# The last two output tiles of each stage computed sequence by sequence, with the layer norm's order rebuilt around them, and the last gated head's order on VectorE

## The edit

Both of the last two output tiles are computed in halves, now in this order: tile 6 of the first sequence, tile 7 of the first (its low-weight products last), tile 6 of the second, tile 7 of the second. Mean and variance of the first sequence are taken after the fourth block of tile 6 of the second. The four norm matmuls of the second sequence move into the next stage's first pair, at its blocks 4, 6 and 7 and after its low parts. VectorE, ScalarE and GpSimd follow: the second sequence's adds, sums and squares lie between the scaling operations of the first, its subtractions come after the low parts of the first, and `variance` is asked for in the middle of the subtractions. The weight split for the next stage's first slot on GpSimd comes after its centring, where the stage is a mixer, and some weight slots of a stage after a mixer have other homes. In the last gated head, the rope of q comes after the first operation of the previous head's output, and the other three operations of that output come after the last level; the wait for that output moves from TensorE to ScalarE.

```diff
--- before.py
+++ after.py
@@ -46,7 +46,7 @@
 SUB_POOL = (4, 5, 6, 7)
 LOW_DVE = (4, 7)
 LOW_POOL = tuple(k for k in range(KD) if k not in LOW_DVE)
-YN = KD + 1
+YN, QN, SN = KD + 2, KD + 1, KD - 1
 PAD = 3
 ROWS = 3 * 32 + NH
 
@@ -429,14 +429,16 @@
 
             return Slot(n0, 0, 2, j, OUT2_HOME if where and j == 2 else where)
 
-        FIRST_HOME = tuple((raw[:, p, :], (wh[:, 0, :], hi_c[:, 2 * T:4 * T])[p], wl[:, p, :]) for p in range(2))
+        FIRST_HOME = tuple((raw[:, p, :], hi_c[:, 2 * p * T:2 * (p + 1) * T], wl[:, p, :]) for p in range(2))
+
+        THIRD_FOURTH = ((src_c, hi_c[:, 4 * T:], low_c), (src_c[:, 2 * T:], hi_c[:, 2 * T:], low_c[:, 4 * T:]))
 
         def ffn_slot(n0, f):
 
             if f < 2:
                 where = FIRST_HOME if n0 in after_mixers else None
             else:
-                where = home(0, 2) if f < 4 else home(8, 10) if f < OUT0 else OUT_HOME
+                where = THIRD_FOURTH if f < 4 and n0 in after_mixers else home(0, 2) if f < 4 else home(8, 10) if f < OUT0 else OUT_HOME
             return Slot(n0, f // 2, 2, f % 2, where)
 
         THIRD_HOME = ((raw[:, 0, :], hi_c[:, 0:2 * T], hi_c[:, 2 * T:4 * T]),)
@@ -634,9 +636,8 @@
                         lo(kt, Slot(n0, i, 2, j, where))
                 lo(kt, Slot(n0, n // 2 - 1, 2, 1, where))
                 if last:
-                    if ln is not None:
-                        pool.wait_ge(sq_done, KD * ln + KD - 2)
                     if where:
+                        pool.wait_ge(sq_done, QN * ln + KD - 2)
                         pool.wait_ge(lo_done, Slot(n0, n // 2 - 1, 2, 1).n + 3)
                     lo(last, Slot(n0, n // 2 - 1, 2, 2))
 
...
@@ -686,12 +687,15 @@
                             lo(KD, Slot(n0, i, 2, j))
                     for j in range(EV_SLOTS - 2, EV_SLOTS + 1):
                         lo(KD, Slot(n0, 0, 2, j))
-                    los(KD, KD, n0 + EV_SLOTS, KD if more else 0, ln=st)
+                    los(KD, KD, n0 + EV_SLOTS, 0)
                 else:
                     los(OD_SLOTS, KD, n0, KD, begun=True)
-                    los(KD, KD, n0 + OD_SLOTS, KD if more else 0, ln=st)
+                    los(KD, KD, n0 + OD_SLOTS, 0)
 
                 centre(st)
+                if more and kind != "ffn":
+                    pool.wait_ge(w_used, stages[st + 1][1] + 1)
+                    lo(KD, next_slot(st, 0))
                 if more:
                     first = int(kind != "ffn")
                     low_of_x(st + 1, 0, LOW_POOL[:first])
@@ -800,6 +804,8 @@
                     mul(1, 0, wl, xh, k)
                 for k in (1, 2, 3, 5, 6):
                     low(0, k)
+                if rest:
+                    rest[KD]()
                 if between:
                     between[0]()
                 for k in LOW_DVE:
@@ -1069,16 +1075,23 @@
                 with pe.Fori(2, last) as i:
                     tiles(i)
 
-                pe.wait_ge(y_done, YN * ln + KD - 1)
-                proj(4, kt, Slot(n0, last, 2, 0, where), rh(False), rl)
-
-                def half(q, first, end):
-
-                    sl = Slot(n0, last, 2, 1, where)
-                    out = ps[:, 5 - q, part(q)]
+                def operands(b, q, k):
+
+                    sl = Slot(n0, last, 2, b, where)
+                    w_h, w_l = (w[:, k * P:k * P + P] for w in (sl.wh, sl.wl))
+                    return w_h, w_l, rh(False)(k)[:, part(q)], rl(k)[:, part(q)]
+
+                def high_here(b):
+                    pe.wait_ge(hi_done, Slot(n0, last, 2, b, where).n + 3)
+
+                def low_here(b):
+                    pe.wait_ge(lo_done, Slot(n0, last, 2, b, where).n + 3)
+
+                def half(b, q, bank, first, end):
+
+                    out = ps[:, bank, part(q)]
                     for k in range(first, end):
-                        w_h, w_l = (w[:, k * P:k * P + P] for w in (sl.wh, sl.wl))
-                        y_h, y_l = rh(False)(k)[:, part(q)], rl(k)[:, part(q)]
+                        w_h, w_l, y_h, y_l = operands(b, q, k)
                         pe.matmul(out, w_h, y_h, start=k == 0, stop=False)
                         pe.matmul(out, w_l, y_h, start=False, stop=False)
                         mm = pe.matmul(out, w_h, y_l, start=False, stop=k == kt - 1)
@@ -1089,32 +1102,47 @@
 
                 S, Q, sq, x7 = lt[:, 0, :], lt[:, 1, :], lt[:, 2, :], x[:, KD - 1, :]
 
+                def sum_of(q):
+                    pe.wait_ge(sum_done, SN * ln + KD - 2 + q)
+                    sums(q, MEAN_BANK, S, True)
+
+                def squares_of(q):
+                    pe.wait_ge(sq_done, QN * ln + KD - 2 + 2 * q)
+                    sums(q, VAR_BANK, Q, True)
+
                 def mean(q):
-                    pe.wait_ge(y_done, YN * ln + KD + 2 + q)
+                    pe.wait_ge(y_done, YN * ln + KD + 2 + 2 * q)
                     sums(q, MEAN_BANK, x7, False).then_inc(mean_mm, 1)
 
                 def variance(q):
-                    pe.wait_ge(sq_done, KD * ln + KD - 1 + q)
+                    pe.wait_ge(sq_done, QN * ln + KD - 1 + 2 * q)
                     sums(q, VAR_BANK, sq, False).then_inc(var_mm, 1)
 
+                pe.wait_ge(y_done, YN * ln + KD - 1)
+                high_here(0)
+                low_here(0)
+                half(0, 0, 0, 0, kt).then_inc(half_mm, 1)
+                high_here(1)
+                out = ps[:, 1, part(0)]
+                for k in range(kt):
+                    w_h, _, y_h, y_l = operands(1, 0, k)
+                    pe.matmul(out, w_h, y_h, start=k == 0, stop=False)
+                    pe.matmul(out, w_h, y_l, start=False, stop=False)
+                sum_of(0)
+                squares_of(0)
+                low_here(1)
+                for k in range(kt):
+                    _, w_l, y_h, _ = operands(1, 0, k)
+                    mm = pe.matmul(out, w_l, y_h, start=False, stop=k == kt - 1)
+                mm.then_inc(half_mm, 1)
+                half(0, 1, 4, 0, 4)
+                mean(0)
+                variance(0)
+                half(0, 1, 4, 4, kt).then_inc(w_used, 1)
                 pe.wait_ge(y_done, YN * ln + KD)
-                sl = Slot(n0, last, 2, 1, where)
-                pe.wait_ge(hi_done, sl.n + 3)
-                pe.wait_ge(lo_done, sl.n + 3)
-                half(0, 0, kt).then_inc(half_mm, 1)
-                pe.wait_ge(y_done, YN * ln + KD + 1)
-                half(1, 0, 2)
-                pe.wait_ge(sum_done, (KD - 2) * (ln + 1))
-                sums(0, MEAN_BANK, S, True)
-                mean(0)
-                half(1, 2, 4)
-                pe.wait_ge(sq_done, KD * ln + KD - 2)
-                sums(0, VAR_BANK, Q, True)
-                variance(0)
-                half(1, 4, kt).then_inc(w_used, 1)
-                sums(1, MEAN_BANK, S, True)
-                sums(1, VAR_BANK, Q, True)
-                return {0: lambda: mean(1), 1: lambda: variance(1)}
+                half(1, 1, 5, 0, kt).then_inc(w_used, 1)
+                return {KD - 4: lambda: sum_of(1), KD - 2: lambda: squares_of(1), KD - 1: lambda: mean(1),
+                        KD: lambda: variance(1)}
 
             def head_var(c, bank, src):
                 pe.wait_ge(rsq_done, c + 1)
@@ -1424,7 +1452,8 @@
                         of_x(0, sl(od_ret(0, 0)), (0, 3))
                     pe.wait_ge(a_off, h + 1)
                     pe.wait_ge(a_pred, LEVELS * h + LEVELS)
-                    pe.wait_ge(mix_done, MIX_EVEN + h)
+                    if h < HG - 1:
+                        pe.wait_ge(mix_done, MIX_EVEN + h)
                     for q in range(SEQS):
                         for tb in range(SB):
                             for sb_ in range(SB):
...
@@ -1710,10 +1739,15 @@
                 split(kt, Slot(n0, KD // 2 - 1, 2, 1, where))
                 squares(KD - 3)
                 if nxt:
-                    split(KD, next_slot(ln, 0))
-                squares(KD - 2)
+                    split(KD, next_slot(ln, 0), next_slot(ln, 0).n)
+                half_square(ln, 0)
                 if nxt:
-                    split(KD, next_slot(ln, 1), next_slot(ln, 1).n)
+                    split(KD, next_slot(ln, 1), next_slot(ln, 0).n)
+
+            def half_square(ln, q):
+                act.wait_ge(y_done, YN * ln + KD + 1 + 2 * q)
+                act.wait_ge(sq_done, QN * ln + KD - 3 + 2 * q)
+                act.activation(lt[:, 2, part(q)], x[:, KD - 2, part(q)], ACT.Square).then_inc(mix_sq, 1)
 
             def layer_norm(ln):
                 more = ln < len(stages) - 1
@@ -1729,7 +1763,8 @@
 
                 def last(q):
 
-                    act.wait_ge(y_done, YN * ln + KD + 2 + q)
+                    act.wait_ge(y_done, YN * ln + KD + 2 + 2 * q)
+                    act.wait_ge(sq_done, QN * ln + KD - 2 + 2 * q)
                     act.activation(lt[:, 2, part(q)], x[:, KD - 1, part(q)], ACT.Square).then_inc(sq_done, 1)
 
                 def log(q):
...
```

(114 more changed lines are left out.)

## What the kernel has to compute

```python
D_MODEL, D_FF, SEQ, DEC_SEQ, DEPTH = 1024, 2816, 256, 256, 2
def layer_norm(x, g, b):
    mu = jnp.mean(x, axis=-1, keepdims=True)
    var = jnp.mean(jnp.square(x - mu), axis=-1, keepdims=True)
    return (x - mu) * lax.rsqrt(var + LN_EPS) * g + b
def swiglu_ffn(x, w_in, w_out):
    gate, up = jnp.split(x @ w_in, 2, axis=-1)
    return (jax.nn.silu(gate) * up) @ w_out
# layer l:
#   x <- LN(alpha*x + 0.5*swiglu_ffn_a(x))
#   x <- LN(alpha*x + mixer_l(x))     # l = 0: mLSTM and RG-LRU; l = 1: gated heads (HGRN2), then retention
#   x <- LN(alpha*x + 0.5*swiglu_ffn_b(x))
def odd_mixer(x, w_in, w_out, lb, hg_norm_g, ret_norm_g, cos, sin):
    q_c, f_f, f_b, i_c, g_c, q_r, k_r, v_r, g_r = _split(x @ w_in, ODD_SIZES)
    y_c = hgrn2_mixer(q_c, f_f, f_b, i_c, g_c, lb, hg_norm_g)          # 8 heads of 128
    y_r = retention_mixer(q_r, k_r, v_r, g_r, cos, sin, ret_norm_g)    # rope on q and k, 4 heads of 256
    return jnp.concatenate([y_c, y_r], axis=-1) @ w_out
```

## The kernel as it stood

| what | value |
|---|---|
| median of 3 runs | 2374.23 us (2373.80 to 2378.65) |
| the profiled execution | 2374.71 us, span in the trace 2372.9 us |
| granted TensorE clock, mean | 0.998 |
| TensorE matmul busy | 2342.7 us, 99% of the span |
| VectorE busy | 1704.2 us, 72% |
| ScalarE busy | 1157.2 us, 49% |
| GpSimd busy | 593.7 us, 25% |
| chain that ended last | TensorE 87%, VectorE 9%, ScalarE 2% |

### Its profile

The page is one execution under the profiler, slowest core; times in us unless marked ns, Lnnn a source line. Parts: engine busy times, 40 slices in busy tenths (PEclk is TensorE's granted clock), DMA queues, the critical chain, the costliest instruction groups (busy, mean ns, idle before and its releaser), DMA issues.

```text
span 2372.9 us, 40263 instructions
## 1 busy us (share of the span) xinstructions
PE 2342.7 (99%) x15948; PEld 2056.6 (87%) x15948; DVE 1704.2 (72%) x2228; ACT 1157.2 (49%) x1664; POOL 593.7 (25%) x310
## 2 busy tenths in 40 slices
PE   9999999999999999999999999999999999999998
PEld 8989987777789989989989988888887888998997
DVE  7818768998779728669728675798887547962857
ACT  5525537885446525535525434555554334542543
POOL 2040044001241030140030144334333334013013
PEclk9999999999999999999999999999999999999999
DMA  5333232222123233323233322222222222323332
GB/s 171 101 108 102 87 113 78 81 85 72 59 84 110 90 103 107 97 90 107 91 104 113 101 91 82 79 81 81 81 79 64 72 80 89 107 92 109 110 99 73
DMA packets 64720, 220.98 MB, mean 93 GB/s; under 512 B 11066, under 2 KB 15674, under 8 KB 64414
## 3 DMA queue, kind: packets, MB, share of 16 engines
q1 hardware_dynamic: 64542, 218.47, 29.4%
HBM read 216.35 MB, written 2.10 MB: 92 GB/s over the span
## 4 chain that ended last, share of the span: by engine, by line
PE 87%; DVE 9%; ACT 2%; issue 1%; POOL 1%; DMA 1%; SPq 0%; ACTq 0%; DVEq 0%
PE ps L735 13%; PE ps L737 13%; PE ps L736 13%; PE ps L921 11%; PE ps L920 11%; PE ps L919 11%; PE ps L717 3%; PE ps L718 3%; PE ps L723 2%; DVE sb_x L2430 1%; PE ps L1374 1%; DVE sb_x L2422 1%; DVE sb_x L2434 1%; PE ps L1432 1%; PE ps L1459 1%
## 5 line engine op out<-in xcount | busy, mean ns | idle before, releaser
L621 POOL TENSOR_TENSOR sb_low<-sb_src,sb_hi 128x1408 fp32r<-128x1408 f32 x60 | 194.5, 3242 | 1086.9 <-ACT sb_hi L1550 1086.9
L621 POOL TENSOR_TENSOR sb_wl<-sb_raw,sb_wh 128x1024 fp32r<-128x1024 f32 x114 | 286.6, 2515 | 523.8 <-ACT sb_wh L1550 500.0
L2239 DVE TENSOR_TENSOR sb_low<-sb_src,sb_hi 128x1024 fp32r<-128x1024 f32 (+1 forms) x304 | 329.5, 1091 | 72.0 <-ACT sb_hi L1614 62.9
L1614 ACT ACTIVATE sb_hi<-sb_src 128x1024 fp32r<-128x1024 f32 (+1 forms) x304 | 286.0, 946 | 186.3 <-PE ps L921 100.7
L919 PE MATMUL ps<-sb_tt,sb_hi 128*128 128x256 f32 x1216 | 344.1, 283 | 0.0
L920 PE MATMUL ps<-sb_tt,sb_low 128*128 128x256 f32 x1216 | 344.1, 283 | 0.0
L921 PE MATMUL ps<-sb_tt,sb_hi 128*128 128x256 f32 x1216 | 344.1, 283 | 0.0
L1550 ACT ACTIVATE sb_wh<-sb_raw 128x1024 fp32r<-128x1024 f32 x139 | 147.0, 1058 | 253.1 <-PE ps L737 222.2
L921 PE MATMUL ps<-sb_xl,sb_hi 128*128 128x256 f32 x912 | 258.1, 283 | 0.0
L920 PE MATMUL ps<-sb_xh,sb_low 128*128 128x256 f32 x912 | 258.1, 283 | 0.0
L919 PE MATMUL ps<-sb_xh,sb_hi 128*128 128x256 f32 x912 | 258.1, 283 | 0.0
(11 more groups left out here) (419 smaller groups left out, 5120.7 us busy)
## 6 DMA issues: line engine op xcount, KB each, us to landing
sb_src<-w_s SPq DMA_DIRECT2D x76, 768.0 KB, 4.3
sb_src<-w_out SPq DMA_DIRECT2D x64, 704.0 KB, 4.1
sb_raw<-w_od SPq DMA_DIRECT2D x80, 512.0 KB, 3.6
sb_raw<-w_ev SPq DMA_DIRECT2D x40, 512.0 KB, 3.7
sb_src<-w_s SPq DMA_DIRECT2D x76, 256.0 KB, 2.9
sb_src<-w_in SPq DMA_DIRECT2D x16, 512.0 KB, 3.6
sb_raw<-w_evo SPq DMA_DIRECT2D x8, 512.0 KB, 3.6
sb_raw<-w_odo SPq DMA_DIRECT2D x8, 512.0 KB, 3.6
```

The costliest lines, as they stand in the source:

```text
L621: pool.tensor_tensor(sl.wl[:, 0:n], sl.raw[:, 0:n], sl.wh[:, 0:n].bitcast(F32), ALU.subtract).then_inc(lo_done, 1)
L1614: act.activation(hi[:, lo_:hi_at, :], groups(i)[g], ACT.Copy).then_inc(hi_s[g], 1)
L2239: dve.tensor_tensor(low[:, a_:b_, :], groups(i)[g], hi[:, a_:b_, :].bitcast(F32), ALU.subtract).then_inc(lo_s[g], 1)
```

## Timing with the edit

Slower: a run takes 0.51% more time than it did.

The changed kernel takes 2386.78 us, the median of 4 runs (2385.69 to 2389.62), against 2374.17 us for the kernel before (4 runs). The ratio is 1.0051 with a 95% interval of 1.0038 to 1.0063: slower by half a per cent, 12.6 us, where 6.7 us less were forecast. The profiled execution took 2385.69 us.

The account below looks back on a forecast made before the run. TensorE, busy for 99% of the span, was taken as the bound, so only its stalls and slow stretches could be won. Minus 6.3, minus 2.5, plus 2.5 and minus 0.3 gave 2367.6 us; likeliest 2367.5, 8 in 10 between 2361 and 2373.

Parts of the forecast that it names:

- The last head's wait: Last gated head: rope of q about 4.5 us earlier ends a 4.88 us TensorE wait and 1.8 us slow clock; minus 6.3 us.
- Splitting tile 6: Stage ends: tile 6 in halves means 256-column matmuls 0.12 us apart, where half of 0.23 is 0.113; plus 2.5 us in all.
- The kernel's end: End of the kernel, which stays as it is: minus 0.3 us.
- 0.5 us won at each boundary: Five boundaries: first norm some 3 us earlier against the pair, its stalls vanish, second norm still waited for; minus 2.5 us.
- the way to the other side: Late mean and variance delay second norm 1.5 us more per boundary, GpSimd stretches VectorE at last head; about 2377 us.

## Review

### Why the prediction was wrong

The forecast was 2367.5 us and the kernel takes 2386.78 us. **The main cause: the rebuilt stage ends, which were forecast to win 2.5 us less 2.5 us of splitting, cost 19.3 us.** With the last head's part alone the kernel took 2367.44 us, so all else of the change is worth 2386.78 - 2367.44 = 19.3 us. The largest single piece of it is that the second sequence's mean and variance are put too late into the next stage's first pair of projections ("the pair"). Moving the matmuls for its square-sum, mean and variance up by one place each, and nothing else, took 7.6 us off (2379.21 us). Below, the pair's stretch is the time from its start to the low-weight matmuls that end the third projection; "by the traces" means by the stretches from tile 6 on, added up over the stage ends of the profiled executions. The second and fifth stage ends follow a mixer.

**The last head's wait: right.** The step was minus 6.3 us, 4.88 us of waiting for the rope of q and 1.8 us of slow clock behind it (6.7 us together, of which the sum took 6.3). Both are gone. The projection starts at 1822.66 without idle time, the clock stays at its upper level, and the head's part alone takes 7 us off (2374.17 or, in the same series of runs, 2374.95 to 2367.44 us). GpSimd does not stretch VectorE there; the rope's operation that took 2.83 us takes 0.68.

**Splitting tile 6: right, as far as the spacing goes.** The step was plus 2.5 us. The trace has 180 matmuls more: 180 products of 512 columns became 360 of 256. At 0.12 us apart instead of 0.227 that is 180 x (0.24 - 0.227) = 2.4 us. No run changed the splitting alone. With the three edits of order told below, the kernel stands 2.1 us above the one with the head's part alone (2369.58 against 2367.44 us), but other gains and losses are in that too.

**The kernel's end: missed.** The step was minus 0.3 us. From tile 6 of the sixth stage to the end the changed kernel takes 29.69 us against 28.84. What follows the last product is 0.8 us shorter (11.08 against 11.85 us), but a wait of 0.9 us for the first sequence's sum and the split lie ahead of it. With the matmuls over the sums taken later it is 28.51 us, 0.3 us under the kernel before.

**"0.5 us won at each boundary": this step failed.** It argued that the first sequence's norm starts some 3 us earlier against the pair, so that its stalls vanish. That much came: at the fourth end its scaling begins 4.3 us before the pair in place of 1.5, and three waits of 0.56 us together are gone. But where 2.5 us were to be won and the split's 2.5 us to be paid, the boundaries lose 1.9, 5.6, 1.8, 1.8 and 7.1 us, 18.2 us in all. Four pieces of it:

1. *The second mean.* The prediction saw that it comes late and that VectorE will idle for it, and named it as the way to the other side, priced together with GpSimd at the head as 2377 us in the end. It is there at all five ends: VectorE idles 1.3 to 1.4 us at four of them and 2.9 at the fifth, in the path that the last matmuls of the pair wait on. In the fourth end the chain comes back to TensorE 15.4 us after the pair's start, where it took 14.6 before. With the mean put earlier, the pair's stretch shrinks by 1.5 to 1.6 us at every end, and at the fourth it takes 18.16 us against 18.85 in the kernel before. So at that end an earlier first norm brings 0.7 us in the pair, about the 0.5 us forecast, and the late mean costs more than twice that. The prediction named this price, 1.5 us a boundary, but the range and the sum were built as though it were not the likeliest case.
2. *GpSimd's splits of the next weights*, at the two ends after a mixer. The prediction sought contention at the last head and none here. In the changed order, tile 6's weights stay in use in both halves until late, so the splits that overwrite them come after the centring: beside VectorE's scaling and just before the pair. The pair waits 1.06 us for its weights, and two of VectorE's adds with two SBUF inputs grow from 0.42 us to 1.49 and 2.00. Put ahead of the centring in the changed kernel, the splits brought 4.5 us by medians; put there with the mean earlier as well, 3.5 us more than the mean alone. By the traces, with the slow clock taken off, it is 4.0 and 3.9 us, 2 us at each of the two ends. So this delay and the late mean add up; neither hides the other.
3. *The first sequence's sum and squares.* The prediction had no wait for them at all. Before, tile 6 of both sequences (5.4 or 7.5 us) gave VectorE time between its adds for tile 5 and this sum; now one half does (2.9 or 4.0 us). An add ahead of it takes 2.65 us beside a split of GpSimd. It took as long before (2.63 us), when tile 6 covered it. TensorE waits 7.1 us in six waits. Taking the matmuls over the sums later brought 4.1 us alone and 6.1 on top of the other two edits by medians, 3.4 and 3.7 by the traces. But waits of 5.7 to 5.8 us for ScalarE's square take their place. In the trace ScalarE has a weight split and a table load just ahead of that square; no run moved them.
4. *The clock.* After waits of 1.74, 1.12, 0.17 and 1.68 us at the fifth end the granted clock is 0.50 for 3.4 us, and the pair's stretch there takes 1.5 us longer than its twin at the second end (23.67 against 22.14). An idle stretch is paid twice when the clock follows; the prediction counted that where the wait went away (the head) and not where new ones came.

The Trainium skill bears on the second piece. Its page "SBUF — State Buffer", section "Who interferes with whom", says that a VectorE instruction with two SBUF inputs contends with a GpSimd instruction that reads SBUF, that the lock is exclusive, and that a VectorE instruction with at most one SBUF input, outside the modes that use two ports, does not contend. The trace agrees: the adds of two SBUF operands take 1.49 and 2.00 us and end 0.3 us after the split, while in the same stretch the adds with one operand in PSUM stay at 0.41 us (711.85, beside the split from 711.39 to 713.78).

All together: the mean earlier, the splits ahead of the centring and the sums later give 2369.58 us, 0.2% under the kernel before. Their pieces by the traces, 7.8, 3.9 and 3.7 us with 1.5 us of slow clock, are 16.9 of the 19.3 us. Even so the kernel stays 2.1 us above what the head's part gives by itself. What the rebuilt ends win in the pair's stretch (1.3 us over the five ends against the kernel before) is less than they lose ahead of it (3.8 us), where the split and the wait for the square lie. So the rebuilt ends do not pay here, even with their order mended.

Two things stay open. The sums are worth 6.1 us by medians on top of the other two and 3.7 by the traces. The rest goes with the clock: without that edit, executions with a mean granted clock of 0.999 take 2372.7 to 2372.9 us and those at 0.997 2375.5 to 2377.3; but no trace of the slower ones was taken. And no run tells how much of the last 2.1 us is the split and how much ScalarE's late square.

### What to carry to other kernels

When one engine makes two norms in turn, price an edit by when the second is done; an earlier first one is worth something only if the inputs of the second (here its mean, made by another engine) move up by as much. When two runs are compared, measure from the start of the same stretch and look at its granted clock; otherwise a slow stretch of the clock can pass for a delay that hides another. List, for each matmul moved into a stream, which idle engine waits for it, and set it where that engine runs dry rather than where TensorE has room. Halving a tile also halves the cover that it gave to the work before it, and keeps its weights in use longer; check what was hidden behind it, and what was waiting to overwrite it, before counting the gain.

### What the runs showed of the hardware

- The granted clock can fall after waits of one to two microseconds, and does not each time. With the splits before the centring it fell to 0.50 at the second end after one wait of 2.13 us and stayed there for 3.4 us; with the mean earlier as well, the same wait of 2.13 us left it at 1.00. In the changed kernel it fell at the fifth end after 1.74, 1.12, 0.17 and 1.68 us of idle time and stayed at 1.00 at the second after 1.73, 1.06, 0.18 and 1.68. The same pattern of waits can cost 1.5 us or nothing. The two levels are those of the Trainium skill, "TensorE: Matmul & The Clock Gate", section "What's actually happening": 1.2 and 2.4 GHz. The windows at 0.50 and 1.00 agree.
- An operation of VectorE with two SBUF inputs that meets a GpSimd operation already under way is not slowed in proportion. It ends a little less than its own usual length after the other does: 0.28 us after it for an add of 128x256 (0.42 us by itself), 0.55 us after it for one of 128x512 (0.69 us by itself; in the kernel before, 1807.18 to 1809.89 beside a split from 1806.95 to 1809.34). So the loss is set by how far the GpSimd operation still has to run: 0.42 us became 1.49 and 2.00 us.
- A releaser named in the trace can be off: the 1.06 us before the pair at 713.99 were put down to an activation that had ended 0.8 us earlier; GpSimd's weight split ended 0.2 us before the matmul began.
